# Products without a reader on TensorE at seven places of a two-block transformer kernel

### Which function is being tuned?

```python
def gated_delta_chunked(q, k, v, g, beta, s0):
    ...
    kb = k * beta[..., None]
    low = jnp.where(strict, jnp.einsum('bhncd,bhnsd->bhncs', kb, k) * decay, 0.0)
    eye = jnp.eye(C, dtype=q.dtype)
    T = lax.linalg.triangular_solve(eye + low, jnp.broadcast_to(eye, low.shape), left_side=True, lower=True)
    u = T @ (v * beta[..., None])
    w = T @ (kb * jnp.exp(G)[..., None])
    ...
    def step(s, inp):
        u_c, w_c, qk_c, qd_c, kd_c, gl_c = inp
        v_new = u_c - w_c @ s
        o_c = qd_c @ s + qk_c @ v_new
        s = s * gl_c[..., None, None] + jnp.swapaxes(kd_c, -1, -2) @ v_new
        return s, o_c
```

### Which lines change?

A helper `spin` issues n products of a constant tile (128x128 of ones against 128x512 of constants) into a PSUM bank; nothing reads what they write. It is called at seven places: 2, 7, 3, 5, 4 and 6 products at the six block edges, and six single ones around the groups of the first inverse. At four places waits come ahead of them.

```diff
+        def spin(pe, bank, n):
+
+            for _ in range(n):
+                pe.matmul(ps[:, bank], ones, consts[:, 0:PANEL], start=True, stop=True)
...
                         for i in range(N_ADA):
                             rows_of(i)
                             columns_of(i)
+                        pe.wait_ge(moved_a, KT // 2)
+                        pe.wait_ge(moved_v, KT // 2)
+                        spin(pe, 0, 2)
...
                             if LAG <= j < 2 * H + LAG:
                                 sum_squares(j - LAG)
+                        spin(pe, 7, 7)
...
+                            pe.wait_ge(moved, PAIRS - 2)
+                            spin(pe, 7, 3)
                             turn(PAIRS - 1)
...
+                            spin(pe, 0, 1)
                             five(0, 0)
                             five(0, 1)
+                            spin(pe, 0, 1)
                             join_five(0, 0)
                             join_five(0, 1)
+                            spin(pe, 0, 1)
                             six(0, 0)
                             six(0, 1)
+                            spin(pe, 0, 1)
                             join_six(0, 0)
                             join_six(0, 1)
+                            spin(pe, 0, 1)
                             turn_all(0)
 
+                            spin(pe, 0, 1)
                             five(1, 0)
...
                                 if t == n_t - 1:
                                     stream.free(pe, n)
+                            if not store:
+                                pe.wait_ge(scaled, 1)
+                                spin(pe, 0, 5)
...
                             stream.free(pe, ab_in[last_panel])
                             total(pe, 5)
+                            pe.wait_ge(rope_done, len(items))
+                            spin(pe, 4, 4)
...
                         def tensor(pe, t):
+                            if t == 0:
+                                spin(pe, 7, 6)
                             pe.wait_ge(gated, t + 1)
```

### What did one profiled run look like?

One profiled execution on the slowest core, in us unless ns is written; L12 is line 12 of the kernel. 1 busy time (PEld: TensorE's weight loads), 2 busy tenths in 40 slices (PEclk: granted clock), 3 DMA queues, 4 the chain that ended last, 5 costly groups with the idle time before them and its releaser, 6 DMA issues. The chain is left out here.

```text
span 1661.1 us, 21626 instructions
## 1 busy us (share of the span) xinstructions
PE 1508.1 (91%) x8409; PEld 909.6 (55%) x8409; DVE 807.3 (49%) x1545; ACT 386.0 (23%) x737; POOL 163.4 (10%) x205
## 2 busy tenths in 40 slices
PE   4999978799999998788999989998897999999977
PEld 2777758389744443364555444444444466656663
DVE  2344556845546468633221154565735045475553
ACT  3222227133201100110100021003511235542230
POOL 0000005000000000000000000002510002112330
PEclk9799988769999999999999999999999999999988
DMA  9423001430487687589999955235022120121120
GB/s 350 126 61 95 1 1 26 120 92 7 156 309 266 244 318 252 222 339 419 410 389 408 405 181 186 101 116 163 1 76 101 51 102 1 51 102 51 53 77 25
DMA packets 121108, 268.02 MB, mean 161 GB/s; under 512 B 28936, under 2 KB 39464, under 8 KB 108203
## 3 DMA queue, kind: packets, MB, share of 16 engines
q1 hardware_dynamic: 115984, 231.00, 39.4%
q0 software_dynamic: 5024, 35.65, 5.2%
HBM read 312.78 MB, written 4.19 MB: 191 GB/s over the span
## 5 line engine op out<-in xcount | busy, mean ns | idle before, releaser
L2923 PE MATMUL ps<-hT,ring 128*128 128x512 f32 x256 | 113.4, 600 | 3.1 <-PEq L2830 2.7
L1531 PE MATMUL ps<-ring,hT 128*128 128x512 f32 x256 | 111.8, 593 | 2.1 <-PEq L191 2.0
L340 DVE SCALAR_TENSOR_TENSOR ada_acc<-ring,cact,ada_acc 128x512 f32<-128x512 f32 x154 | 104.1, 747 | 0.5
L645 PE MATMUL ps<-hT,ring 128*128 128x256 f32 x384 | 90.7, 392 | 5.3 <-PEq L191 5.3
L2558 PE MATMUL ps<-hT,ring 128*128 128x512 f32 x208 | 90.4, 592 | 0.0
L645 PEld LDWEIGHTS ps<-hT,ring 128*128 128x128 f32 x384 | 74.5, 196 | 19.6 <-issue 8.0
L2923 PEld LDWEIGHTS ps<-hT,ring 128*128 128x128 f32 x256 | 48.5, 193 | 61.9 <-issue 61.9
L1531 PEld LDWEIGHTS ps<-ring,hT 128*128 128x128 f32 x256 | 48.0, 190 | 60.6 <-issue 60.5
L2189 DVE TENSOR_TENSOR hid<-silu,ps 128x256 f32<-128x256 f32 x12 | 5.1, 422 | 133.6 <-ACT silu L2139 133.6
L2558 PEld LDWEIGHTS ps<-hT,ring 128*128 128x128 f32 x208 | 39.5, 190 | 48.5 <-issue 48.3
L736 DVE SCALAR_TENSOR_TENSOR conv<-xpad,taps,conv 128x512 f32<-128x512 f32 (+1 forms) x96 | 63.6, 663 | 3.4
(11 more groups left out here) (551 smaller groups left out, 2684.4 us busy)
## 6 DMA issues: line engine op xcount, KB each, us to landing
ring<-in_expert_w SPq DMA_DIRECT2D x44, 1024.0 KB
far<-in_expert_w POOLq DMA_DIRECT2D x44, 1024.0 KB
ring<-in_w_in SPq DMA_DIRECT2D x16, 2048.0 KB, 11.3
ring<-in_ada_w SPq DMA_DIRECT2D x12, 2048.0 KB, 10.4
ring<-in_w_ada SPq DMA_DIRECT2D x12, 2048.0 KB, 8.4
ring<-in_expert_w POOLq DMA_DIRECT2D x22, 1024.0 KB
far<-in_expert_w SPq DMA_DIRECT2D x22, 1024.0 KB
ring<-in_w_in_c SPq DMA_DIRECT2D x10, 2048.0 KB, 7.7
```

The lines of the kernel that those rows point to most:

```text
L340: ins = dve.scalar_tensor_tensor(out=part, in0=slot[:, kt], scalar=c[:, kt:kt + 1], in1=part, op0=ALU.mult, op1=ALU.add)
L645: ins = pe.matmul(ps[:, j % BANKS, s * L:(s + 1) * L], slot[:, kt, (j % 4) * P:(j % 4 + 1) * P], (hTc, hTx)[s][:, kt], start=(kt == 0), st ...
L1531: ins = pe.matmul(ps[:, 2 + i % BANKS], hTx[:, kt, t * P:(t + 1) * P], stream.slot(n)[:, kt], start=(kt == 0), stop=(kt == KT - 1))
L2923: ins = pe.matmul(bank, slot[:, kt, j % 4 * P:(j % 4 + 1) * P], hT[:, kt], **edge)
```

### How fast was the old version?

| what | value |
|---|---|
| median time (3 runs) | 1667.85 us (1665.56 to 1668.71) |
| the profiled execution, own time | 1662.74 us |
| its span in the profile | 1661.1 us |
| PE (TensorE matmul) busy | 1508.1 us, 91% |
| DVE, ACT, POOL busy | 807.3, 386.0, 163.4 us |
| mean granted TensorE clock | 0.952 |

### What was predicted before the run?

TensorE, busy for 91% of the span, was taken to bound the stretches behind all seven places, through its clock. 5 us from the first inverse plus 6 us from all edges made 11 us less: 1657 us, range 1648 to 1667 us.

### What happened to the run time?

Run time went down by 1.2%.

| executions | kernel before, us (median) | with the change, us (median) | ratio | 95% interval |
|---|---|---|---|---|
| the result (3 and 3) | 1667.85 | 1646.43 | 0.9879 | 0.9856 to 0.9902 |
| again, later (13 and 4) | 1665.40 | 1650.78 | 0.9919 | 0.9893 to 0.9945 |
| again, on another chip than the row above (22 and 6) | 1662.41 | 1648.64 | 0.9909 | 0.9879 to 0.9940 |

The change makes the kernel faster, by 21.4 us in the first comparison and by 14.6 and 13.8 us in the two later ones (differences of medians). The medians in this document leave out one slow execution of 2654.69 us, of the change without its products in the inverse, whose granted clock was 0.554. The two profiled executions of the first comparison have spans of 1661.1 and 1644.8 us, 16.3 us apart.

The account below looks back on a forecast made before the run.

Parts of the forecast that it names:

- the inverse: First inverse: added products keep the clock up, gaining 10 us less 4.8 us of their own, 5 us net.
- the last turn: Last turn of the preparation: a transfer wait follows it, so its added products give under 1 us.
- a single product: First inverse: each product without a reader costs 0.8 us at full clock, so six cost 4.8 us on the path.
- waiting for ScalarE: First inverse: 27 us of half-clock work becomes about 14 us plus more waiting for ScalarE, say 17 us.
- The rival: First inverse: clock stays half, products cost 9.6 us, edges return only 3 us: 1674 us; slower by over 0.2% given 0.11.
- The edges together: All block edges: less half-clock work after restarts, counted as 6 us gained in all.
- a deduction for gaps of about 3 us: Block edges: gaps of about 3 us remain where the clock can fall again, so all edges count only 6 us.
- That they delay nothing: Block edges: added products run inside idle time that ends on other engines, so they cost no time.
- The six products ahead of the last projection: Ahead of the last projection: six products take 4.8 us of a wait of 8.6 us.
- After the modulation: Edge after modulation: less half-clock work after the restart, an estimated 1 to 2.5 us saved.

### Why was the prediction right in direction and too small in size?

**The main cause.** TensorE's clock. The change puts products that nobody reads where TensorE idles or does small work; the granted clock, 1.2 GHz before in work behind each of the seven places, is 2.4 GHz in most of that work, though not behind the modulation. In the first inverse it was 0.50 to 0.62 of full and is 1.00, and the stretch fell from 32.9 to 26.65 us. With the same products cut to two columns the kernel was 0.33% slower than before and the clock over the inverse 0.53: it is the work in the array that counts. The mean clock of the span rose from 0.952 to 0.975.

**Forecast 11 us faster, 1657 us; measured 21.4 us, 1646.43 us,** 1.6 us below the low end of the range, and 14.6 and 13.8 us when the two kernels were timed again. The last 13.8 us divide into 5.7 us, lost again without the products in the inverse, and about 8 us for everything but them; on another chip everything but them gave 6.7 us. What the first comparison shows beyond that is luck of three executions on each side, as far as the larger samples tell: those of the kernel before had a median of 1667.85 us, against 1662.4 to 1665.4 us in larger samples, and those with the change 1646.43 us, against 1648.64 and 1650.78 us. So two things missed: a term, the last turn below, and the spread of the executions.

**The inverse: right, with two sizes off.** Five us net were forecast for it. Measured were 6.3 us in the stretch of the trace and 5.7 us when the inverse's products were taken out of the whole change. The two sizes nearly cancelled: a single product takes 1.05 us of the path instead of 0.8 us, and there is next to no waiting for ScalarE, since the product stands where that wait would have been. The rival, single products too few to hold the clock, did not come about: the clock stayed at 1.00 also with the products of the inverse alone.

**The last turn of the preparation: the step that failed.** The forecast had it followed by a transfer wait and so worth under 1 us. That wait is for the second weight panel of the gate projection, and the panel goes into the ring slot of the first: its transfer starts only when the first panel's products are done. Partly at half clock these took 16.45 us, at full clock 13.90 us; the sync engine waited 10.3 us for TensorE before and 7.8 us after. So the transfer and all that follows come forward: 3.9 us were lost when these three products were taken out of the change, and the inverse began 2.3 us earlier with them alone.

**The edges together: near as a sum, off in the parts.** All edges, the last turn among them, were put at 6 us after a deduction for gaps of about 3 us in which the clock could fall again; without the inverse's products the change gave 6.7 and about 8 us. With only the three places of the second network (after the input projection, after the first residual projection, ahead of the last projection) the kernel was 0.32% (5.3 us) faster. The gaps left right behind the products there are 1.2, 1.2 and 0 us and the clock did not fall in them (after the first residual it did a little later, at a mean of 0.55 over 1274 to 1277 us). Between the two traces these places gave 1.9, 2.5 and 3.1 us. That sum has chance in it: from the last product of the input projection to the last of the kernel it was 510.9 to 514.6 us in seven profiles with these products, and 522.4 (the kernel before), 522.6, 517.6 and 517.4 us in four without products of full width there. That they delay nothing was nearly right: the first attention product stands 0.6 us and the last projection's first transpose 0.5 us later against what precedes it. The six products ahead of the last projection took 7.1 us and not 4.8, as the clock was at half for part of them (0.51 over 1600 to 1602 us).

**The early edges: a gain that did not come.** After the modulation 1 to 2.5 us were hoped for. The first q/k/v product came 1.7 us earlier, but the clock fell again in the small products behind it and was 0.50 from 56 to 72 us, where before it was 0.50 from 60 to 68 us and 0.83 and 0.89 in the 4 us on either side: the first transpose after q/k/v came 3.0 us later than before. In five other profiles with these products it came 1.4 to 1.7 us later, and 1.4 us with two columns; in three profiles without them the shift was -0.2 to +0.9 us. After q/k/v the deduction was in place: in the remaining gap of 2.8 us the clock fell, and about 1.2 us of the transposes was won (5.05 against 6.25 us for the first 32 records). In another profiled execution of the same kernel, with the same gap, the clock stayed at 1.00 and they took 3.69 us.

**What stays open.** The parts do not add up when each stands alone. The inverse alone measured 0.2 us by the medians (0.9991, 0.9973 to 1.0008), the last turn alone 1.3 us (1.0001, 0.9985 to 1.0016), though inside the whole they are worth 5.7 and 3.9 us and their traces show the same gain in the stretch itself. In the profile with the inverse alone the lead of 5.4 us behind the delta rule had shrunk to 0.7 us at the first product of the routed experts' weights. The traces point to chance of the executions. From the first product of the router's block to the first full-width one of the input projection all eleven profiled executions have the same instructions; it took 308.1 us in the kernel before, the shortest of them, and 309.5 to 317.3 us in the others. The moment of arrival does not order them: the three that reached the router first (676 to 679 us) took 317.3, 312.1 and 309.5 us, the three that reached it last (687 to 688 us) 314.5, 308.1 and 313.3 us. So no sign shows that a lead is lost because it is a lead, but eleven executions cannot rule it out, and the medians of the two kernels with one part alone stay unexplained.

### What carries over to other kernels?

Where TensorE's granted clock is half although it seems busy, look at what it is busy with: one dense product of 512 columns between groups of 32x32 and 64x64 products held full clock here; six cost 6.3 us and took 12.6 us off the rest of the stretch. A transfer wait behind a slow stretch doesn't make that stretch free; see first who frees the buffer that the transfer goes into. And parts worth 3 to 6 us need many executions on one chip and several traces compared at the same points of the program, since one program's executions differ by as much: two traces alone credited the change with 1.7 us that were a chance fall of the clock.

### What did the runs show of the hardware that was not expected?

The clock falls not only in idle time. The Trainium skill, "TensorE: Matmul & The Clock Gate", section "HAM oscillation — how this bites in real kernels", ties such falls to waits for transfers between groups of products. The trace agrees for the waits here (0.50 over 312 to 320 us in the kernel before, TensorE idle for a weight panel) and shows a second way. In the kernel before it stayed at 0.50 from 340 to 364 us with PE shown busy for 1.59 us or more of every 2 us. The products are 32x32 and 64x64 at first; from 354 us on groups of eight 128x128 records stand between them, and still the clock rose only between 364 and 366 us. With one product of 512 columns between the groups it was 1.00 throughout; with products of two columns in the same places it was 0.53 over 336 to 366 us.

A gap of the same length does not always have the same effect on the clock. Behind q/k/v, with 2.8 us of idle time left, two profiled executions of the kernel after had it at 0.50 over 241 to 243 us and at 1.00; behind a wait of 1.24 us ahead of the first residual projection the same instructions took 5.37 and 3.67 us.

Executions of the same instructions differ in how fast weights arrive: 384 and 394 GB/s over the same 240 us, and 6 us in the moment at which the next network's input projection was reached. On one chip alone the kernel before spread from 1655.9 to 1671.5 us over 22 executions.
